# A streaming encoder layer on one core: loads and TensorE work at the begin of the program

**Trace summary.** How to read it: one execution, slowest core, us unless ns; L and a number is a source line. 1 busy time by engine, 2 the same in 40 slices (tenths; PEclk the granted TensorE clock), 3 DMA queues, 4 the chain that set the end, 5 groups by cost and what they waited for, 6 DMA issues and landing times.

```text
span 2110.2 us, 34141 instructions
## 1 busy us (share of the span) xinstructions
PE 1977.7 (94%) x11669; PEld 1868.7 (89%) x11669; DVE 1595.1 (76%) x2247; ACT 1067.0 (51%) x2031; POOL 453.6 (21%) x405
## 2 busy tenths in 40 slices
PE   6889989989997889999999989999999899999997
PEld 6778778778786789999999989999999899999997
DVE  7767877677688798878887967777777867777776
ACT  5555454554644555555555635544445534444443
POOL 3545657566567100100000001000000100000000
PEclk9989999999998999999999999999999999999999
DMA  6767686676764598767877876657767755555554
GB/s 181 200 188 218 194 250 204 198 234 213 212 214 148 172 328 251 241 193 240 269 244 229 292 232 206 190 165 225 230 184 243 240 165 175 178 178 177 176 176 128
DMA packets 368591, 442.17 MB, mean 210 GB/s; under 512 B 24640, under 2 KB 298592, under 8 KB 368448
## 3 DMA queue, kind: packets, MB, share of 16 engines
q1 hardware_dynamic: 366560, 434.64, 67.1%
q0 software_dynamic: 1888, 5.67, 0.8%
HBM read 346.00 MB, written 94.32 MB: 209 GB/s over the span
## 4 chain that ended last, share of the span: by engine, by line
PE 63%; DVE 13%; issue 9%; POOL 7%; DMA 4%; ACT 3%; SPq 1%; POOLq 0%; DVEq 0%; ACTq 0%
PE results L2086 20%; PE tail L2086 14%; PE scores_a L2086 13%; PE aux L2086 8%; PE results L1870 6%; DVE w_lo L1383 2%; DVE xc L1436 1%; DVE hn_lo L1524 1%; DVE xg_lo L1393 1%; POOL xrow L927 1%; POOL prob L956 1%; DMA out<-yout 1%; ACT w_hi L997 1%; POOL xrow L929 1%; PE aux L1990 1%
## 5 line engine op out<-in xcount | busy, mean ns | idle before, releaser
L1061 ACT ACTIVATE w_hi<-w_raw 128x512 fp32r<-128x512 f32 (+1 forms) x424 | 299.6, 729 | 339.8 <-PE results L2086 156.7
L1534 DVE TENSOR_TENSOR w_lo<-w_raw,w_hi 128x512 fp32r<-128x512 f32 (+1 forms) x424 | 342.0, 824 | 21.6 <-ACT w_hi L1061 21.1
L1870 PE MATMUL results<-xg_hi,w_hi 128*128 128x448 f32 (+1 forms) x560 | 214.6, 383 | 32.5 <-DVE w_lo L1383 24.7
L1870 PE MATMUL results<-xg_lo,w_hi 128*128 128x448 f32 (+1 forms) x560 | 201.7, 360 | 0.0
L1870 PE MATMUL results<-xg_hi,w_lo 128*128 128x448 f32 (+1 forms) x560 | 201.4, 360 | 0.0
L997 ACT ACTIVATE w_hi<-raw 128x1024 fp32r<-128x1024 f32 x110 | 116.4, 1058 | 159.4 <-PE results L1870 153.2
L2086 PE MATMUL results<-hn_hi,w_hi 128*128 128x348 f32 x576 | 187.2, 325 | 7.1 <-ACT held L1288 1.9
L1383 DVE TENSOR_TENSOR w_lo<-raw,w_hi 128x1024 fp32r<-128x1024 f32 x110 | 155.4, 1413 | 40.2 <-ACT w_hi L997 40.1
L2086 PE MATMUL results<-hn_lo,w_hi 128*128 128x348 f32 x576 | 185.1, 321 | 0.0
L2086 PE MATMUL results<-hn_hi,w_lo 128*128 128x348 f32 x576 | 185.1, 321 | 0.0
L1870 PEld LDWEIGHTS results<-xg_hi,w_hi 128*128 128x128 f32 x560 | 109.2, 195 | 54.8 <-issue 27.2
(11 more groups left out here) (274 smaller groups left out, 5677.6 us busy)
## 6 DMA issues: line engine op xcount, KB each, us to landing
w_raw<-s_raw SPq DMA_DIRECT2D x120, 512.0 KB, 3.9
w_raw<-in_w_up SPq DMA_DIRECT2D x144, 256.0 KB, 4.0
w_raw<-in_w_down SPq DMA_DIRECT2D x144, 256.0 KB, 3.6
w_lo<-s_scratch SPq DMA_DIRECT2D x72, 512.0 KB, 4.2
w_hi<-s_scratch SPq DMA_DIRECT2D x144, 256.0 KB, 3.4
raw<-in_w_in SPq DMA_DIRECT2D x70, 512.0 KB, 5.0
s_raw<-xrow SPq DMA_DIRECT2D x46, 512.0 KB, 5.6
s_scratch<-w_lo SPq DMA_DIRECT2D x36, 512.0 KB, 5.5
```

Of the source, the lines that this page charges most:

```text
L1061: nc.scalar.activation(ring(w2_hi, u, ks[0], len(ks)), raw_slots(u, ks[0], len(ks)), ACT.Copy)\
L1534: nc.vector.tensor_tensor(w2_lo[u.s][:, PHYS[ks[0]]:PHYS[ks[0]] + len(ks), :], raw_slots(u, ks[0], len(ks)), ring(w2_hi.bitcast(F32), u, k ...
L1870: last = nc.tensor.matmul(out, wt, x(kx), start=(start and i == 0 and part == 0), stop=(stop and i == len(ks) - 1 and part == 2))
```

**Timings so far.**

| what | value |
|---|---|
| time, median of 3 runs | 2112.52 us (2111.16 to 2114.32) |
| span of the profiled execution | 2110.2 us |
| TensorE matmul busy | 1977.7 us (94%) |
| VectorE busy | 1595.1 us (76%) |
| ScalarE busy | 1067.0 us (51%) |
| GpSimd busy | 453.6 us (21%) |
| mean DMA traffic | 210 GB/s |

**Reference program.**

```python
def block(x, cache_k, cache_v, conv_prev, h_prev, norm_mix_g, w_in, ...):
    xn = rmsnorm(x, norm_mix_g)
    z = xn @ w_in                                   # 1024 -> q 512 | k 128 | v 128 | u 512 | gate 512
    q, k, v, u, gt = ...
    attn_out, nk, nv = attn_prompt(q, k, v, attn_sinks)      # or attn_sample, with the caches
    lru_h, nconv, nh = rglru_branch(u, conv_prev, h_prev, conv_w, conv_b,
                                    gate_a_w, gate_a_b, gate_x_w, gate_x_b, lru_lambda)
    lru_out = jax.nn.gelu(gt, approximate=True) * lru_h
    h = x + jnp.concatenate([attn_out, lru_out], axis=-1) @ w_out
    hn = rmsnorm(h, norm_ffn_g)
    y = h + jnp.square(jax.nn.relu(hn @ w_up)) @ w_down
    return y, nk, nv, nconv, nh
```

**Change tried.** Nine small vector loads move from SyncE's queue to ScalarE's. The first load of weights, two pieces with 256 columns each, becomes one piece with the first unit's 128 columns and a semaphore of its own, and two pieces with the second unit's. `ones` is set first on GpSimd, and TensorE makes products of `ones` with itself, into a bank that nothing reads, at four places ahead of the first block.

```diff
@@ sync
             first = Block1(0)
             load_x(first, 0)
-            for at, rows, source in (
-                    (V_GMIX, 8, norm_mix_g[0]), (V_GFFN, 8, norm_ffn_g[0]),
...
-                sp.dma_start(vrows[at:at + rows, :], source.rearrange("(r p) -> r p", p=P)).then_inc(vec_in, 16)
             load_x(first, 1)
             load_x(first, 2)
-            load_group1(0)
+            first_unit, first_cols = raw[:, 0, :].rearrange("p (c n) -> p c n", c=KT), UNIT_COLS[0]
+            sp.dma_start(first_unit[:, :, 0:P], win_v[:, :, first_cols:first_cols + P]).then_inc(raw_first, 16)
+            for c in (slice(0, 4), slice(4, 8)):
+                sp.dma_start(first_unit[:, c, P:2 * P], win_v[:, c, first_cols + P:first_cols + 2 * P]).then_inc(raw_in[0], 16)
             sp.dma_start(sink8[:, :], attn_sinks.to_broadcast([P, 8])).then_inc(const_in, 16)
-            sp.wait_ge(const_set, 3)
+            sp.wait_ge(const_set, 4)
@@ gpsimd
+            nc.gpsimd.memset(ones[:, :], 1.0).then_inc(const_set, 1)
             nc.gpsimd.memset(ident[:, :], 0.0).then_inc(const_set, 1)
-            pool.wait_ge(const_set, 1)
+            pool.wait_ge(const_set, 2)
...
             nc.gpsimd.memset(gate_w[:, :, :, :], 0.0).then_inc(const_set, 1)
-            nc.gpsimd.memset(ones[:, :], 1.0).then_inc(const_set, 1)
@@ scalar, split1
-                act.wait_ge(raw_in[g % 2], 32 * (loads + g // 2 + 1))
+                if blk.first and n == 0:
+                    act.wait_ge(raw_first, 16)
+                else:
+                    act.wait_ge(raw_in[g % 2], 32 * (loads + g // 2 + 1))
@@ scalar, begin
             first = Block1(0)
+            for at, rows, source in (
+                    (V_GMIX, 8, norm_mix_g[0]), (V_GFFN, 8, norm_ffn_g[0]),
...
+                nc.scalar.dma_start(vrows[at:at + rows, :], source.rearrange("(r p) -> r p", p=P)).then_inc(vec_in, 16)
             act.wait_ge(vec_t, 1)
@@ tensor
+            def keep_busy(times):
+
+                for _ in range(times):
+                    nc.tensor.matmul(banks[3][:, 0:P], ones[:, :], ones[:, :], start=True, stop=True)
+
             first = Block1(0)
+            pe.wait_ge(const_set, 1)
+            keep_busy(8)
             transpose_x(first, 0)
+            keep_busy(2)
             pe.wait_ge(vec_in, 9 * 16)
             nc.tensor.transpose(banks[4][:, 0:VROWS], vrows[:, :], ident[0:VROWS, 0:VROWS]).then_inc(vec_t, 1)
             transpose_x(first, 1)
+            keep_busy(2)
             transpose_x(first, 2)
+            keep_busy(10)
             mix_block(first)
```

More of the change, by code:

```diff
@@ L372, in build_program @@
         raw_in = [sem(f"raw_in{s}") for s in range(2)]
+        raw_first = sem("raw_first")
         w_hi_done, w_lo_done = sem("w_hi_done"), sem("w_lo_done")
@@ L688, in _ @@
             load_x(first, 0)
-            for at, rows, source in (
-                    (V_GMIX, 8, norm_mix_g[0]), (V_GFFN, 8, norm_ffn_g[0]),
-                    (V_CW, 16, conv_w[0].rearrange("t n -> (t n)")), (V_CB, 4, conv_b[0]),
-                    (V_BA, 4, gate_a_b[0]), (V_BX, 4, gate_x_b[0]), (V_LAM, 4, lru_lambda[0]),
-                    (V_SC, 12, state_conv[0, 0].rearrange("t n -> (t n)")), (V_SL, 4, state_lru[0, 0])):
-                sp.dma_start(vrows[at:at + rows, :], source.rearrange("(r p) -> r p", p=P)).then_inc(vec_in, 16)
             load_x(first, 1)
             load_x(first, 2)
-            load_group1(0)
+            first_unit, first_cols = raw[:, 0, :].rearrange("p (c n) -> p c n", c=KT), UNIT_COLS[0]
+            sp.dma_start(first_unit[:, :, 0:P], win_v[:, :, first_cols:first_cols + P]).then_inc(raw_first, 16)
+            for c in (slice(0, 4), slice(4, 8)):
+                sp.dma_start(first_unit[:, c, P:2 * P], win_v[:, c, first_cols + P:first_cols + 2 * P]).then_inc(raw_in[0], 16)
             sp.dma_start(sink8[:, :], attn_sinks.to_broadcast([P, 8])).then_inc(const_in, 16)
-            sp.wait_ge(const_set, 3)
+            sp.wait_ge(const_set, 4)
             for g, w in enumerate((gate_a_w, gate_x_w)):
@@ L1209, in _ @@
             first = Block1(0)
+            for at, rows, source in (
+                    (V_GMIX, 8, norm_mix_g[0]), (V_GFFN, 8, norm_ffn_g[0]),
+                    (V_CW, 16, conv_w[0].rearrange("t n -> (t n)")), (V_CB, 4, conv_b[0]),
+                    (V_BA, 4, gate_a_b[0]), (V_BX, 4, gate_x_b[0]), (V_LAM, 4, lru_lambda[0]),
+                    (V_SC, 12, state_conv[0, 0].rearrange("t n -> (t n)")), (V_SL, 4, state_lru[0, 0])):
+                nc.scalar.dma_start(vrows[at:at + rows, :], source.rearrange("(r p) -> r p", p=P)).then_inc(vec_in, 16)
             act.wait_ge(vec_t, 1)
@@ L1875, in transpose_x @@
                 if blk.first and r == 0:
-                    pe.wait_ge(const_set, 2)
+                    pe.wait_ge(const_set, 3)
                 in_first = (1, 1, 2, 0)[r]
```

**Predicted.** A serial start through the first weights was taken to bound the gain: 0.95, 0.7 and 0.45 us, together 2.1, against 0.5 to 1 us for extra products. Net 1.5 to 2 us gave 2110.7 us, range 2108.2 to 2113.2.

**Outcome.** About level: a run takes 0.22% more time than it did.

The changed kernel took 2118.98 us (median of 7 runs, 2114.43 to 2120.47), the kernel before, beside it, 2113.69 us (2111.16 to 2114.65). The ratio is 1.0022, 95% interval 1.0012 to 1.0033: about 4.7 us slower, between 2.5 and 7.0.

What follows compares the result with a forecast made beforehand.

Steps and rivals of the forecast that it cites:

- Without the vectors' issues SyncE starts the second tile and the weights about 2.7 us sooner, and ScalarE's wait of 0.95 us for the weights ends.: Program start: nine issues of about 0.3 us leave SyncE, and weights no longer end ScalarE's wait, worth 0.95 us.
- What remains is the chain of copies, released by the vectors and the transposes.: ScalarE before the first weight split: once the weights' wait is gone, its copies of transposed x set the start; no size given.
- The second copy 0.7 us sooner, 0.95 us less wait: 1.65 us.: ScalarE at the start: the copy at 9.20 us begins about 0.7 us sooner, and the 0.95 us weight wait ends.
- The full clock gives 0.45 us in the last chunk of the first unit.: TensorE, first unit: products of ones bring the full clock forward; only the last chunk's three products count, 0.45 us.
- The pair of products ahead of the vectors' transpose moves ScalarE's copies by 0.5 to 1 us.: TensorE at the start: extra products of ones with 128 columns, about 0.5 us each, cost about 0.5 to 1 us.
- The strongest way to a slower time: the first eight products last 4 us and hold back the transposes.: TensorE start: clock stays low, two pairs add 1 us each, copies end 1.5 us later, 2114.0 us; chance of slower 0.05.

**Why the prediction was wrong.**

The forecast was 1.5 to 2 us faster, 2110.7 us in a range up to 2113.2, with a chance of 0.05 for more than 0.2% slower; measured were 2118.98 us, 4.7 us (0.22%) slower than before by the ratio. The main cause: the nine vector loads land late. TensorE's transpose of them began at 10.38 us instead of 5.64, ScalarE's program has its copies of x and the first weight split behind it, and the split began 3.61 us later. With this part of the change alone, in the kernel before, the transpose began at 10.18 us, the split at 15.74, and the time rose by a ratio of 1.0017 (1.0003 to 1.0031). With the vectors back on SyncE's queue and everything else kept, the transpose began at 6.86, the split at 11.85, and the ratio was 0.9994 (0.9984 to 1.0004).

Step by step:

- *Without the vectors' issues SyncE starts the second tile and the weights about 2.7 us sooner, and ScalarE's wait of 0.95 us for the weights ends.* Right. SyncE issued the second tile at 1.20 us instead of 4.32 and the first weights at 2.89 instead of 5.91, and the split followed on the last copy without a wait.
- *What remains is the chain of copies, released by the vectors and the transposes.* This is the step that failed, in what it took for granted and priced at nothing: that the vectors would land as before. They were issued at the same time (the last at 3.93 us, 3.98 before), but no longer had only the first tile of x for company. Between 4 and 6 us the DMA engines were busy throughout, at 231 GB/s (before, 58), and of the 128 packets of the vectors' queue 41 had moved by 5 us, the last by 9.5. With the same queue and issue times, but the later tiles and the weights held back until the vectors were in, that stretch moved 5 GB/s, all 128 packets had moved by 5 us, and the transpose began at 5.75. The place of the vectors in SyncE's program was doing work: it kept the bulk loads behind them. The Trainium skill, "DMA: Bandwidth & Descriptors", section "Issuing engines are not separate DMA queues", says that transfers started by different engines run on the same 16 DMA engines and interleave, and that a second issuer saves only its issue time; the trace agrees, with 10.38 against 5.75 us.
- *The second copy 0.7 us sooner, 0.95 us less wait: 1.65 us.* Near, counted from the vectors on. From the transpose of the vectors to the split it took 6.19 us instead of 7.32, 1.13 us less with the products' delay in it; without the products it took 5.56, 1.76 less. With the vectors back in SyncE's queue and no products, the split came 1.12 us sooner than before, mostly by the wait for the weights: the tiles were again issued at 4.32 us and after, and the last copy of x began at 10.82 instead of 10.88.
- *The full clock gives 0.45 us in the last chunk of the first unit.* The clock was not up there, so it gave 0; what it would give was not measured. From the first split to the sqrt of the norm it was 14.36 us before and 14.36 with the change, and 14.35 to 14.37 in every variant, with the products or without. The products of ones did bring the clock up for the first chunks (0.29 us a product at 22.58 us, 0.44 in the first chunks of the kernel without them), but it was down for the last four (0.44 at 24.88; granted clock 0.50 from 24 to 30 us). In between, TensorE waited for VectorE, 0.30, 0.30 and 1.47 us at a time. The Trainium skill, "TensorE: Matmul & The Clock Gate", section "Part 1: The HAM clock gate (the "warmup" mystery)", has a default clock that is throttled and that activity releases; the trace agrees in direction, with 0.29 us behind the products and 0.44 without.
- *The pair of products ahead of the vectors' transpose moves ScalarE's copies by 0.5 to 1 us.* Right in size, by luck where the vectors are late: that pair was done at 7.54 us, long before the vectors, and cost nothing. The 0.69 us by which the split came sooner without products belong to the pair ahead of the third tile's transposes, whose copy ScalarE awaited 1.05 us instead of 0.41. With the vectors on SyncE's queue the products ahead of the vectors did move the first copy, by 0.76 us, but the split by 0.01 only: the second tile's transposes, at the higher clock, took 0.85 us instead of 1.54.
- *The strongest way to a slower time: the first eight products last 4 us and hold back the transposes.* The wrong rival. The eight took 3.78 us, but TensorE then still waited 0.34 us for the first tile, and without any products the vectors' transpose still began at 10.32 us.

The vectors' packets themselves were late, not only the signal of their completion. Up to 6 us their company was nearly all rows of x: of the 289 other packets 253 had 2 to 8 KB (a row of x has 4 KB, one of the first weights 512 bytes), and 70 of the vectors' 128 had moved. The other 58 moved among the last rows of x and the weights. Open stays how much of the delay either load makes by itself. And the part of the change that is not harmful, the first unit's weights by themselves, made the split 1.1 us sooner, but neither kernel with the vectors on SyncE's queue differs from before beyond its interval.

**What to carry to other kernels.**

In this kernel the order of loads in one engine's program was a schedule: small loads that everything waits for were protected by standing ahead of the bulk loads. Moving them to another engine's queue saved issue time (3 us), and the bulk loads that it let go were then in the way of the very loads that were moved (10.38 us instead of 5.64). Before moving a load to a second queue, ask what the first queue will start sooner, and whether the consumer of the moved load stands ahead of everything else in its engine's program.

**What the runs showed of the hardware.**

- Nine loads of 2 to 8 KB, 32 KB in all, took until 10.3 us from a last issue at 3.93 when the other tiles and the weights, 1.8 MB, were issued beside them, and until 5.75 us at the latest with the first tile alone.
- An issue itself can be held up. The 4 KB load of the sinks, behind the weights on SyncE, took 0.54 us to issue before and 3.37 with the change, in SyncE's timeline:

```profile
4.59 3.37 SPq L696 DMA_DIRECT2D sink<-in_attn_sinks  x1
```

  The first pieces with 128 columns have rows of 512 bytes instead of 1 KB. The first 14 us moved 4027 packets for 2.65 MB, against 3054 for 2.72 MB before. With the vectors on ScalarE's queue and the old pieces, the sinks' issue took 0.61 us. What holds an issue up is not shown.
- The granted clock in these profiles reads 1.00 from the begin until it first falls, also where products run at the lower level: in the kernel before, from 16 to 24 us, it read 1.00 while weight products of 288 columns started 0.24 us apart, that is 1.2 columns a ns (1.2 GHz). In the changed kernel the same spacing stands at 24.88 us, where the reading is 0.50, and at 22.58 us it is 0.14.
